# Cross-attention values in three one-pass products, 512 columns wide, beside the latent attention

**Profile.** The page is one execution under the profiler, slowest core; times in us unless marked ns, Lnnn a source line. Parts: engine busy times, 40 slices in busy tenths (PEclk is TensorE's granted clock), DMA queues, the critical chain, the costliest instruction groups (busy, mean ns, idle before and its releaser), DMA issues.

```text
span 2733.1 us, 69341 instructions
## 1 busy us (share of the span) xinstructions
PE 2482.5 (91%) x30594; PEld 2069.3 (76%) x30602; DVE 1878.2 (69%) x2212; ACT 1594.6 (58%) x2166; POOL 383.0 (14%) x180
## 2 busy tenths in 40 slices
PE   6998999999999999989999999988989898898988
PEld 6866666778767777666667877777888887888877
DVE  5566564345355565666643345479999999999998
ACT  5454345333453343534443334568888988888886
POOL 0000001000000000000020000013423423244233
PEclk9999999999999999999999999989999999999999
DMA  6411221133446454211211333379999999999996
GB/s 218 147 48 49 63 62 40 63 116 104 137 159 218 140 163 126 71 49 36 90 32 41 104 108 120 110 287 387 390 383 385 390 386 390 381 387 388 385 392 234
DMA packets 304059, 531.47 MB, mean 194 GB/s; under 512 B 18544, under 2 KB 145776, under 8 KB 303376
## 3 DMA queue, kind: packets, MB, share of 16 engines
q1 hardware_dynamic: 303616, 525.99, 54.6%
q10 hardware_dynamic: 144, 1.05, 0.1%
HBM read 524.91 MB, written 2.10 MB: 193 GB/s over the span
## 4 chain that ended last, share of the span: by engine, by line
PE 50%; DVE 34%; ACT 8%; issue 6%; DMA 1%; POOLq 0%; POOL 0%; ACTq 0%; DVEq 0%; SPq 0%
DVE arena L2993 24%; PE bank L882 10%; PE bank L775 6%; PE bank L747 4%; PE bank L1403 4%; PE bank L1356 3%; DVE yacc L3001 2%; PE bank L1419 2%; PE bank L902 2%; PE bank L853 2%; PE bank L686 2%; PE bank L843 2%; PE bank L1138 1%; DMA ring<-in_moe_w_gate 1%; PE bank L962 1%
## 5 line engine op out<-in xcount | busy, mean ns | idle before, releaser
L2993 DVE TENSOR_TENSOR arena<-ring,arena 128x2048 bf16<-128x2048 f32 x334 | 828.6, 2525 | 1.3 <-ACT arena L2214 1.3
L2214 ACT ACTIVATE arena<-ring 128x2048 bf16<-128x2048 f32 x334 | 636.5, 1911 | 97.3 <-DMA ring<-in_moe_w_down 29.3
L1507 PE MATMUL bank<-arena 128*128 128x0 bf16 x10752 | 493.6, 209 | 95.0 <-DVE arena L2993 89.4
L1507 PEld LDWEIGHTS bank<-arena 128*128 128x128 bf16 x10752 | 481.2, 100 | 108.3 <-DVE arena L2993 98.4
L1657 POOL TENSOR_TENSOR arena<-yacc,arena 128x512 bf16<-128x512 f32 x112 | 325.8, 2920 | 941.5 <-ACT arena L2237 941.4
L882 PE MATMUL bank<-feat,ring 128*128 128x256 f32 x1408 | 371.5, 402 | 9.3 <-ACT arena L1719 4.2
L882 PEld LDWEIGHTS bank<-feat,ring 128*128 128x128 f32 x1408 | 260.1, 196 | 73.6 <-issue 26.6
L1524 PEld LDWEIGHTS bank<-arena 128*128 128x128 bf16 x5376 | 237.7, 98 | 23.5 <-issue 22.4
L1524 PE MATMUL bank<-arena 128*128 128x0 bf16 x5376 | 244.6, 206 | 8.0 <-POOL arena L1657 4.8
L1634 POOL TENSOR_TENSOR arena<-arena 64x512 f32<-64x512 f32 x16 | 22.4, 1401 | 1027.5 <-ACT arena L1866 858.0
L1726 ACT ACTIVATE arena<-bank 128x256 f32<-128x256 f32 x120 | 46.0, 383 | 152.2 <-PE bank L747 88.5
(11 more groups left out here) (402 smaller groups left out, 4047.5 us busy)
## 6 DMA issues: line engine op xcount, KB each, us to landing
ring<-in_moe_w_gate SPq DMA_DIRECT2D x112, 1024.0 KB, 8.3
ring<-in_moe_w_up SPq DMA_DIRECT2D x112, 1024.0 KB, 7.9
ring<-in_moe_w_down SPq DMA_DIRECT2D x112, 1024.0 KB, 8.4
ring<-in_w_in SPq DMA_DIRECT2D x76, 1024.0 KB, 5.2
ring<-in_xa_w_kv SPq DMA_DIRECT2D x16, 1024.0 KB, 5.4
ring<-in_ffn_w_gate SPq DMA_DIRECT2D x11, 1024.0 KB, 5.3
ring<-in_ffn_w_up SPq DMA_DIRECT2D x11, 1024.0 KB, 5.5
ring<-in_ffn_w_down SPq DMA_DIRECT2D x11, 1024.0 KB, 6.8
```

What stands on the lines that cost most here:

```text
L1507: m = mm(o, w[k // 4][wi][:, k % 4, col:col + P], xg[:, e % 2, xi, k, :].shape_from_register(width[e % 2]), start=i == 0 and k == 0, stop= ...
L2214: sc.activation(w_parts[b][0], ring[:, b * FFN_SLOT:(b + 1) * FFN_SLOT], ACT.Copy).then_inc(S["w_hi"], 1)
L2993: v.tensor_tensor(w_parts[b][1], ring[:, b * FFN_SLOT:(b + 1) * FFN_SLOT], w_parts[b][0], ALU.subtract).then_inc(S["w_lo"], 1)
```

**Starting point.**

| | us |
|---|---|
| time, median of 3 runs (lowest to highest) | 2735.45 (2728.28 to 2741.06) |
| the profiled execution, its span | 2735.29, 2733.1 |
| PE busy, DVE busy, ACT busy in the span | 2482.5, 1878.2, 1594.6 |
| first side unit to last product of the latent attention, layer 0 | 638.95 to 688.65 |
| PE busy in 650 to 680 of it | 30.0 of 30 |
| DVE busy, ACT busy in 650 to 680 | 15.84, 13.56 |
| copy of one head's result out of its bank, on ACT (L2104) | 0.38 |
| reciprocal and two scalings of one head, on DVE (L2766, L2770) | 0.94 |
| DVE idle before the attention's first maximum, layer 0 (L2753) | 13.43 |
| idle between the bank copies of the gate stage ahead, on ACT (L1726) | 3.07 each |

**Reference program.**

```python
def memory_xattn(h, mem_n, w_q, w_kv, w_o):
    q = (h @ w_q).reshape(B, T, XA_HEADS, XA_HEAD)
    k, v = _split(mem_n @ w_kv, (D_MODEL, D_MODEL))     # v: 256 tokens x 1024, contraction over 1024
    ...
    logits = jnp.einsum('bthd,bmhd->bhtm', q, k).astype(jnp.float32) * XA_HEAD ** -0.5
    p = jax.nn.softmax(logits, axis=-1).astype(v.dtype)
    o = jnp.einsum('bhtm,bmhd->bthd', p, v).reshape(B, T, D_MODEL)
    return o @ w_o
```

**Patch.** The values' weights are loaded as two contraction halves of 512 output columns instead of four blocks of 256 columns over the whole contraction. Each of the 16 units beside the attention becomes 6 one-pass matmuls of 512 columns (two steps of the contraction, three products each). ACT makes the high parts of the memory rows and of the first two chunks during the gate stage ahead of the attention, and of the last two chunks in heads 0 and 3. DVE makes the low parts: of the rows and the first two chunks ahead of its attention loop, of the last two at the end of iterations 0 and 3 of that loop. The results leave their banks in four copies of 512 columns instead of eight of 256.

```diff
--- before.py
+++ after.py
@@ -184,6 +184,8 @@
         x_hi, x_lo = (rounded(n, start).rearrange("p (a b) -> p a b", a=KT) for n, start in (("x_hi", 23552), ("x_lo", 26560)))
         mix_hi = [rounded(f"mix_hi{i}", start) for i, start in enumerate((19456, 21504, 12800))]
         late_hi = [nc.alloc_sbuf_tensor_at("late_hi0", [P, SLOT], F32R, offset=ring_end - 4 * (RINGF - 6 * SLOT))]
+        value_hi = [nc.alloc_sbuf_tensor_at(f"value_hi{i}", [P, SLOT], F32R, offset=ring_end - 4 * (RINGF - (4 + i) * SLOT)) for i in range(2)]
+        value_hi += [late_hi[0], value_hi[0]]
         late_hi += [rounded(f"late_hi{i + 1}", start) for i, start in enumerate((17208, 14128))]
         mix_lo = [nc.alloc_sbuf_tensor_at(f"mix_lo{i}", [P, SLOT], F32R, offset=ring_end - 4 * (RINGF - i * SLOT)) for i in range(MIX_SLOTS)]
 
@@ -460,7 +462,7 @@
             for i in range(4):
                 yield col_chunk(w, G0 + 2 * D + 256 * i, 256)
             for i in range(4):
-                yield col_chunk(xa_kv[l], D + 256 * i, 256)
+                yield half_chunk(xa_kv[l], D + 512 * (i // 2), i % 2)
             for i in range(4):
                 yield half_chunk(w_mix[l], 512 * (i // 2), i % 2)
             for i in range(4):
@@ -706,14 +708,14 @@
 
             nproj, side_first = [0], [0]
 
-            def proj_slot():
+            def proj_slot(width=T):
                 n = nproj[0] % 2
                 nproj[0] += 1
 
                 due = c.need("proj_evac", 1, spare=2)
                 if due is not None:
                     pe.wait_ge(S["proj_evac"], due)
-                return bk(n, 0, 256)
+                return bk(n, 0, width)
 
             def side_slot():
 
@@ -894,18 +896,29 @@
 
             def values_beside():
 
-                for _ in range(4):
-                    w = chunk(MIX_SLOTS).rearrange("p (k n) -> p k n", k=KT)
+                pe.wait_ge(S["x_hi"], c.need("x_hi", 2))
+                pe.wait_ge(S["x_lo"], c.need("x_lo", 2))
+                for i in range(4):
+                    half, s = i % 2, pe_s.pos % MIX_SLOTS
+                    chunk(MIX_SLOTS)
+                    pe.wait_ge(S["mix_lo"], c.need("mix_lo"))
+                    w_hi, w_lo = (a[:, :].rearrange("p (k n) -> p k n", k=4) for a in (value_hi[i], mix_lo[s]))
+                    if not half:
+                        outs = []
                     for t in range(TT):
-                        o = proj_slot()
-                        for k in range(KT):
-                            m = mm(o, memf[:, k, t * P:(t + 1) * P], w[:, k, :], start=k == 0, stop=k == KT - 1)
-                            if k == 0:
-                                release(m)
-                            if k == KT - 1:
-                                m.then_inc(S["proj_full"], 1)
+                        if not half:
+                            outs.append(proj_slot(2 * T))
+                        for k in range(4):
+                            for p, (a, b) in enumerate(((x_hi, w_hi), (x_hi, w_lo), (x_lo, w_hi))):
+                                m = mm(outs[t], a[:, 4 * half + k, t * P:(t + 1) * P], b[:, k, :],
+                                       start=not half and k == 0 and p == 0, stop=half == 1 and k == 3 and p == 2)
+                                if k == 0 and p == 0:
+                                    release(m)
+                            if k == 3:
+                                if half:
+                                    m.then_inc(S["proj_full"], 1)
                                 owed[0] += t
-                            if k % 4 == 3:
+                            if k % 2:
                                 yield
 
             def gate_and_latent_beside():
@@ -1723,7 +1736,7 @@
                 nproj[0] += 1
                 act.wait_ge(S["proj_full"], c.need("proj_full"))
                 act.wait_ge(*c.last())
-                sc.activation(dst, bk(n, 0, 256) if dst.shape[-1] != 8 else
+                sc.activation(dst, bk(n, 0, dst.shape[-1]) if dst.shape[-1] != 8 else
                   bk(n, 0, 16).rearrange("p (a b) -> p a b", a=2), f, **kw).then_inc(*c.inc("proj_evac"))
 
             def rows_high(src, h):
@@ -1786,12 +1799,14 @@
                     yield 0
                     yield 1
 
-            def values_beside():
+            def values_beside(l):
 
                 for n in range(8):
-                    i, t = n // 2, n % 2
-                    yield
-                    evac(vt_x[:, t, i * 256:(i + 1) * 256])
+                    yield
+                    if n in (0, 3):
+                        mix_high(l, -14 + n // 3, value_hi[2 + n // 3])
+                    if n % 4 > 1:
+                        evac(vt_x[:, n % 2, n // 4 * 512:(n // 4 + 1) * 512])
                     yield
 
             def side_gates(dst, units, banks=(7,) * KT):
@@ -2157,9 +2172,13 @@
                     sc.activation(rl[n % 4], bk(2 + h % 4, 0, 256), ACT.Relu).then_inc(*c.inc("ix_rl"))
                 for n in range(8):
                     evac(gate_ml[:, n, :])
+                    if n in (0, 1):
+                        rows_high(memf, n)
+                    if n in (3, 5):
+                        mix_high(l, -16 + n // 4, value_hi[n // 4])
                 gates(gate_ml)
                 sc.preload_act_table_set("natural_log_exp_and_others")
-                attention(8, 1, True, values_beside())
+                attention(8, 1, True, values_beside(l))
 
             def xattn(l):
                 normed_high()
@@ -2743,7 +2762,7 @@
                         dve.wait_ge(*c.last())
                     yield
 
-            def attention(heads, masked, merge):
+            def attention(l, heads, masked, merge):
                 neg = negm.rearrange("p a b -> p (a b)")
 
                 def largest(h):
@@ -2773,6 +2792,8 @@
                         merge(h - 1)
                     if h + 2 < heads:
                         largest(h + 2)
+                    if h in (0, 3):
+                        mix_low(late_slot(l, -14 + h // 3), value_hi[2 + h // 3])
                 merge(heads - 1)
 
             def cross():
@@ -2852,8 +2873,12 @@
                 dve.wait_ge(*c.last())
                 v.scalar_tensor_tensor(negm, negm, 1e30, C("fill").rearrange("p (a b) -> p a b", a=2), ALU.mult, ALU.add).then_inc(*c.inc("dve_step"))
                 dve.wait_ge(*c.last())
+                for h in range(2):
+                    rows_low(memf, h)
+                for n in range(2):
+                    mix_low(late_slot(l, -16 + n), value_hi[n])
                 c.skip("at_Of", 8 * l)
-                c.skip("proj_evac", KT)
+                c.skip("proj_evac", 4)
                 dve.wait_ge(S["gate_sig"], c.need("gate_sig", 2))
 
                 def merge(h):
@@ -2864,7 +2889,7 @@
                     v.tensor_tensor(yacc[:, h, :], yacc[:, h, :], gate_ml[:, h, :], ALU.add).then_inc(*c.inc("merged"))
                     dve.wait_ge(*c.last())
 
-                attention(8, True, merge)
+                attention(l, 8, True, merge)
 
             def residual(l, first):
                 for h in range(2):
```

**Outcome.** New time over old: 1.0044, so close to no change.

The kernel with the change takes 2747.66 us (median of 15 runs, 2742.84 to 2763.57), the kernel before 2739.19 us in its 15 runs. The ratio is 1.0044 with a 95% interval of 1.003 to 1.0057, so the change costs 12.0 us (8.2 to 15.6). The profiled execution took 2747.66 us, its span is 2745.6 us.

A forecast was written before the change was run, and what follows sets the result against it. PE, busy without a gap in the attention, was taken as the bound there. Per layer -4.6 + 8.4 + 3.4 = +7.2 us, +14.4 for two: 2750 us, 2737 to 2758 in 8 of 10 cases.

The forecast's parts named there:

- slow stretches: Latent attention: PE runs slow after each of two new stalls, 1.7 us each, +3.4 us a layer.
- the two chains: Heads 0 and 3: copy, high part, low part, scaling and handovers take 5.9 us against 1.73, +4.2 each, +8.4 a layer.
- the shorter units: Side units beside the attention take 1.40 us instead of 1.73, saving 0.33 in about 14 of 16, -4.6 us a layer.
- the handovers: Between engines, from the end of head 0's product to head 1's transposes: about 0.4 us of the 5.9.
- The work ahead of the attention: High and low parts made before the attention fit idle time: ACT 3.07 us between copies, DVE 13.43 before its first maximum.
- The other side: Heads 0 and 3: next head's scaling already done before DVE's wait, so only shorter units remain, -9 us, 2726 us.

**Why the prediction was right.**

**Main cause.** The kernel is slower because the low parts of the last two value chunks stand ahead of the next head's scaling in DVE's program order, and each has to wait for a high part that ACT makes only after the current head's result is copied out. This makes PE wait 4.45 us twice in each layer, and PE works at a lower clock for some us behind each wait. In layer 0 waits and slow stretches cost 12.8 us and the shorter products win 4.0. With the two low parts taken one iteration later and nothing else altered, the kernel took 2730.79 us, 6.6 us (3.3 to 9.6) faster than the kernel before instead of 12.0 us slower.

**Direction and sum.** The prediction was 2750 us, 14.4 us over the kernel before. Measured were 12.0 us (8.2 to 15.6) in the main comparison and 17.8 us (12.9 to 22.7) when the same kernel was run again on one chip. The time 2747.66 us lies within the range of 2737 to 2758. The prediction gave a chance of 0.50 to a slowdown of over 0.5% and 0.43 to a change within 0.5%; the slowdown was 0.44% in the main comparison and 0.65% in the second. In the traces the attention stage grew from 43.87 to 52.65 us in layer 0 and from 43.87 to 52.59 in layer 1; the prediction had 7.2 us a layer for it, measured were 8.8 and 8.7. That the total came so near is in part luck: the stages were forecast 3.1 us too short over both layers, and in the traced pair the rest of the program happened to be 5.0 us shorter.

Where the 8.78 us of layer 0 come from, by the starts of the transposes of each head (rows of the kernel before, where a head takes 663.85 - 658.23 = 5.62 us):

```profile
650.02 1.03 PE L1257 MATMUL bank<-arena 128*128 128x256 f32 x4
...
658.23 0.60 PE L686 MATMUL bank<-cs,arena 128*128 128x128 f32 x4
...
663.85 0.60 PE L686 MATMUL bank<-cs,arena 128*128 128x128 f32 x4
...
689.12 7.13 PE L1356 MATMUL bank<-ring,yacc 128*128 128x512 f32 x16 [0.47 <-ACT arena L2104]
```

| from the transposes of | before | after | difference |
|---|---|---|---|
| head 0 to head 1 | 7.36 | 11.58 | +4.22 |
| head 1 to head 2 | 5.62 | 6.36 | +0.74 |
| head 2 to head 3 | 5.62 | 4.96 | -0.66 |
| head 3 to head 4 | 5.61 | 9.58 | +3.97 |
| head 4 to head 5 | 5.62 | 7.76 | +2.14 |
| head 5 to head 6 | 5.62 | 4.98 | -0.64 |
| head 6 to head 7 | 4.76 | 4.11 | -0.65 |
| head 7 to the output mix | 3.66 | 3.32 | -0.34 |

By the prediction's terms, in us for layer 0: the two chains 8.6 (taken as 8.4), the slow stretches behind them 4.2 (3.4), all the rest, which is the shorter units, -4.0 (-4.6).

**The shorter units** were taken as 0.33 us each, 4.6 us a layer. The size is right: a head without a wait takes 4.96 us instead of 5.62, and with no parts made inside the attention at all (the last two chunks' parts left out and others' high parts used for them) the stage took 39.31 and 38.92 us, 4.6 and 4.9 less than before, and the kernel was 10.1 us faster (4.7 to 15.6). The sum with the chains counts too many of them: two of the 14 units stand inside the two chains and save nothing there, and what was measured beside the chains is 4.0 us.

**The chain in heads 0 and 3** (copy of the head's result, high part, low part, scaling of the next head, one behind the other) was taken as 5.9 us in place of a unit of 1.73, 4.2 us each. Right: from the start of head 0's product with the values to the transposes of head 1, PE took 652.61 - 650.02 = 2.59 us before and 657.63 - 650.76 = 6.87 us after, 4.28 us more, and head 3 the same (2.59 and 6.88). The links were as in the trace of before: 0.39 for the copy, 1.91 for the high part, 2.29 for the low part, 0.17 and 0.74 for the scaling. Left out was that the copy starts only when the last matmul of the product has drained, 0.39 us after the side unit's first matmul starts (651.43 to 651.82); the handovers, taken as 0.4, were 0.3. The Trainium skill, PSUM — Partial Sum Buffer, section Engine vs sequencer instructions, states that the queues of ScalarE and VectorE are strict FIFO. The trace agrees: DVE sat idle for 3.92 us ahead of the low part while the exponentials that the next scaling needed had been ready since 646.29 us.

**The slow stretches** (PE at a lower clock behind a wait) were taken as 1.7 us behind each wait, 3.4 a layer, because the wait of 4.41 us at head 0 of the kernel before had been followed by such a loss. Against the 4.96 us of an undisturbed head, the heads behind the two waits took 6.36 and 7.76 us in layer 0 and 1645.44 - 1637.69 = 7.75 and 1666.63 - 1660.00 = 6.63 in layer 1, so 4.2 and 4.5 us a layer. This term was the most mis-sized, by about 1 us a layer. Its mechanism held: with useless products inside the waits of heads 1 and 4 the transposes and logits behind them took 0.66 and 1.03 us instead of 1.11 and 1.91, and the stage 48.3 us. With the wait of head 0 filled as well the stage took 46.6 us, the clock from 640 to 700 us was 1.00 instead of 0.86, and the kernel stood 4.1 us over the one before where the change itself stood 17.8 us over it on the same chip. In the trace of the change the granted clock is 0.50, the lower of its two levels (1.2 GHz), from 657.63 to 660.40 us and from 678.53 to 684.30, right behind the two waits, and 1.00 (2.4 GHz) from 660.50 to 663.90 and from 684.40 to 690. The Trainium skill, TensorE: Matmul & The Clock Gate, section What's actually happening, states that the clock is either full or half and falls when the engine idles. The trace agrees: behind a wait, at 0.50, one-pass products of 512 columns start 0.43 us apart, and 0.23 us apart later, at 1.00.

**The work ahead of the attention** was taken as free. It was: DVE made the low parts of the rows and of the first two chunks from 628.75 to 636.10 us, and then still had 6.06 us of idle time before its first maximum. Head 0's transposes started 8.02 us after the logits ahead of them (638.03 to 646.05), 8.03 before.

**The other side**, that DVE's scaling of the next head would be done before the low part, did not happen in this kernel, but it is just what the version with the low parts one iteration later does. The prediction gave 9 us of gain, 2726 us, for it; that version gained 6.6 and took 2730.79, because heads 1 and 4 still lost 2.8 us a layer together.

**What stays open.** The two comparisons of the same change gave 12.0 and 17.8 us, with intervals that overlap from 12.9 to 15.6. The stages were alike in the two traces (52.65 and 52.59 us, 52.69 and 52.67), so the difference lies outside them: 2640.4 us there in the first and 2648.6 in the second, 6.7 of it between the stages. Of the first comparison's 15 executions ten took 2742.84 to 2748.09 us with a mean granted clock of 0.972 to 0.976, and five took 2753.58 to 2763.57 with 0.969 to 0.971; the second comparison's six took 2750.89 to 2761.31 with 0.967 to 0.973. So a lower clock goes with the longer times; what sets it in the rest of the program was not tested. Filling only two of the waits shortened the stages by 4.4 and 4.3 us but gave 9.6 us over the kernel before (4.9 to 14.0), which is not told apart from 12.0 and lies 8 us below 17.8. The traces differ by some us also ahead of the stage, where the program is nearly the same: the first transposes of layer 0 begin between 645.25 and 649.71 us, and between 645.97 and 649.71 in kernels that run the same program up to there. So how much of each slow stretch reaches the end is known to a few us only.

**What to carry to other kernels.**

When work is slipped into an engine's idle time, look at where its instruction stands in that engine's order and what it waits for there, not only at whether the idle time is long enough: DVE had about 2.7 us idle in a head of 5.62 (14.2 of the 30 us from 650 to 680 in the trace of before), enough for the added 2.3 us, and PE waited 4.45 us all the same, because the added instruction waited for another engine in front of an urgent one. Put such an instruction behind the urgent one, or one round later, when what it waits for is done. Count for each new wait of TensorE of this length also the slow stretch behind it, here 1.4 to 2.8 us on a wait of 4.45.

**What was not expected of the hardware.**

Waits of the same length, 4.45 us, were followed by slow stretches of different length. In layer 0 the head behind the first took 6.36 us and the one behind the second 7.76; in layer 1 it was 7.75 and 6.63. What differed is when the clock fell and came back: behind the first wait of layer 0 the granted clock was 0.50 up to 660.40 us, 2.8 us after PE had started again, behind the second up to 684.30, 5.8 us after. Behind the second wait of layer 1 even the transposes were fast (0.66 us) and only the logits slow (1.86 us). Why waits of one length differ so is open. The timeline of PE of the kernel with the change, behind the second wait of layer 0, shows the clock turn in the middle of the work:

```profile
683.28 0.63 PE L913 MATMUL bank<-late_hi,x_lo 128*128 128x512 f32 x1
683.71 1.33 PE L1270 MATMUL bank<-arena 128*128 128x256 f32 x4
684.69 0.59 PE L913 MATMUL bank<-late_hi,x_hi 128*128 128x512 f32 x1
685.12 0.40 PE L913 MATMUL bank<-mix_lo,x_hi 128*128 128x512 f32 x1
```

The product of 512 columns lasts 0.63 us before 683.71 and 0.40 us after it. Keeping TensorE busy with products whose results nobody reads made a kernel faster by 13.7 us on the same chip (17.8 less 4.1), although it added 15 of them per layer.
